# Four slots for split weights, side-by-side first units, finer norm steps, adjacent activation parts and a table by sine in a three-block FP32 transformer kernel

### What does this kernel compute?

```python
def rmsnorm_2(x, g):
    xf = x.astype(jnp.float32)
    y = xf * lax.rsqrt(jnp.mean(xf * xf, axis=-1, keepdims=True) + EPS)
    return (y * g.astype(jnp.float32)).astype(x.dtype)

def swiglu_half(h, w1, w3, w2):
    return 0.5 * ((jax.nn.silu(h @ w1) * (h @ w3)) @ w2)

def second_block(x, ...):
    for l in range(DEPTH_2):
        x = x + swiglu_half(rmsnorm_2(x, g_ffn1[l]), w1_ffn1[l], w3_ffn1[l], w2_ffn1[l])
        h = rmsnorm_2(x, g_mix[l])
        ...                                   # three branches, gated and merged
        x = x + merged.astype(x.dtype) @ w_out[l]
        x = x + swiglu_half(rmsnorm_2(x, g_ffn2[l]), w1_ffn2[l], w3_ffn2[l], w2_ffn2[l])
    return rmsnorm_2(x, g_final)
```

### Which lines change?

`whi` and `wlo` get four slots; the ring of raw buffers stays at three. A split waits for the unit four before, and the last split ahead of a norm moves into the stage. The first two units of a feed-forward stage of the second block are multiplied side by side, activation tile by activation tile. The squares of t=1 and its transposes go in two halves. `h_both` is laid out so that both parts of a tile are adjacent. The S5 table is made in one step: VectorE computes all angles in turns and reduces them, ScalarE takes the sine twice. Loops over feed-forward units are unrolled, and three loads of constants move from GpSimd's queue to ScalarE's.

```diff
-        whi = sb("whi", [P, RING, UW], FR)
-        wlo = sb("wlo", [P, RING, UW], FR)
-        h_both = sb("h_both", [P, 2, KD, TOK], FR)
+        whi = sb("whi", [P, SPLIT, UW], FR)          # SPLIT = 4, RING = 3
+        wlo = sb("wlo", [P, SPLIT, UW], FR)
+        h_both = sb("h_both", [P, KD, 2, TOK], FR)
...
+        def split_act(act, s, l=None):
+            u = unit(s, l) + RING
+            act.wait_ge(S(f"raw_in{u % RING}"), (u // RING + 1) * 16)
+            if u >= SPLIT:
+                act.wait_ge(S("pe_done"), plan.unit_done(*owner(u - SPLIT)))
+            act.activation(whi[:, slot(u), :], raw[:, u % RING, :], ACT.Copy).then_inc(S("hi_done"), 1)
...
-            while s < P:                              # GpSimd: the table by doubling, 7 turns
-                nc.gpsimd.tensor_tensor(a[0], E_c[:, :, 0:s], pc, ALU.mult)
...
+                act.activation(E_s, e_turn, ACT.Sin, scale=float(np.float32(TWO_PI)))
+                step(act.activation(e_near, e_turn, ACT.Abs))
+                act.activation(E_c, e_near, ACT.Sin, scale=-float(np.float32(TWO_PI)), bias=half_pi)\
+                   .then_inc(S("E_ready"), 1)
...
+            def s5_turns():                           # VectorE, right behind norm_split(1)
+                step(tt(e_turn, col("steps", 0, P).unsqueeze(1).to_broadcast([P, ST, P]),
+                        turn_step.unsqueeze(2).to_broadcast([P, ST, P]), ALU.mult))
+                step(ts(e_near, e_turn, MAGIC, ALU.add))
+                step(ts(e_near, e_near, MAGIC, ALU.subtract))
+                step(tt(e_turn, e_turn, e_near, ALU.subtract))
+                ts(e_turn, e_turn, HALF_LOW, ALU.min, -HALF_LOW, ALU.max).then_inc(S("turns"), 1)
...
-                    up_high(k0, 0, 1, n)
-                    up_high(k0 + 1, 1, 1, n)
-                    norm_turn(0, n)
-                    up_high(k0, 0, 0, n)
-                    up_low(k0, 0)
-                    up_high(k0 + 1, 1, 0, n)
-                    up_low(k0 + 1, 1)
+                    first_high(1, n)
+                    turn_0(n)
+                    first_high(0, n)
+                    first_low(k0, 0)
+                    first_low(k0 + 1, 1)
...
+                def first_high(t, n):
+                    for kk in range(KD):
+                        pe.wait_ge(S("h_lo"), splits(n) + ((1 - t) * KD + kk + 1))
+                        for par in range(2):
+                            for half in range(2):
+                                out = pairs[:, 2 * par + half, :].rearrange("p (a t) -> p a t", a=2)
+                                pe.matmul(out[:, :, t * P:(t + 1) * P], w(k0 + par, l, (half * KD + kk) * P, P)[0],
+                                          h_both[:, kk, :, t * P:(t + 1) * P], start=t == 1 and kk == 0, stop=False)
...
-                squares(n, 1, 0, D, 0).then_inc(S("sq_t1"), 1)
+                act.wait_ge(S("x_t1a"), n - 1)
+                squares(n, 1, 0, 512, 0)
+                act.wait_ge(S("x_t1"), n - 1)
+                squares(n, 1, 512, 512, 3).then_inc(S("sq_t1"), 1)
```

More of the change, by code:

```diff
@@ L54 @@
 RING = 3
+SPLIT = 4
 U_MIX1, U_FFN, U_MIX2 = 37, 3 * NI, 30
@@ L84 @@
                ("gq_nope", 1), ("gk_nope", 1), ("gq_rope", DROPE), ("gk_rope", DROPE), ("inv_freq", DROPE // 2),
-               ("lam_re", ST), ("lam_im", ST), ("log_dt", ST), ("conv_b", 2 * NF), ("conv_w", 6 * NF)):
+               ("lam_re", ST), ("lam_im", ST), ("log_dt", ST), ("steps", P), ("conv_b", 2 * NF), ("conv_w", 6 * NF)):
     C1[_n] = (_at, _w)
@@ L166, in norm, with early @@
             small(f"{tag}T{c}", None, layer)
-    def early(after):
+    def early(after, cs):
         if after:
-            for c in range(2):
+            for c in cs:
                 small(f"{after[0]}U{c}", None, after[1])
@@ L185, in ffn @@
             if place == "big":
+                early(after, (0,))
                 small(tag + name + "t0a", None, layer)
-                early(after)
+                early(after, (1,))
             small(tag + name, place, layer)
@@ L196, in mix_job @@
         if j == "wo":
-            early(after)
+            early(after, range(2))
             small(j, "big", layer)
@@ L400, in build_program @@
         btmp = area(XS, 512).rearrange("p (a j c) -> p a j c", a=2, j=ST)
-        e_tmp = [area(GT + 1024 * i, 1024).rearrange("p (j t) -> p j t", j=ST) for i in range(4)]
+        e_turn, e_near = (area(GT + 2048 * i, 2048).rearrange("p (j t) -> p j t", j=ST) for i in range(2))
         kt_x = area(R, 1024).rearrange("p (h t) -> p h t", h=XH)
@@ L435, in slot @@
         def slot(u):
-            return u % RING
+            return u % SPLIT
         def wait(eng, name, v):
@@ L503, in _, with owner, split_dve @@
                 sp.wait_ge(S(f"raw_in{r}"), 16 * len(range(r, U_ALL, RING)))
[L506 to L524, removed]
+        def owner(u):
+            if u < U_BLOCK1:
+                return u, None
+            return (u - U_BLOCK1) % U_LAYER, (u - U_BLOCK1) // U_LAYER
+        def split_act(act, s, l=None):
[4 more added lines that the diff above has]
+            act.activation(whi[:, slot(u), :], raw[:, u % RING, :], ACT.Copy).then_inc(S("hi_done"), 1)
+        def split_dve(dve, s, l=None):
+            u = unit(s, l) + RING
+            dve.wait_ge(S("hi_done"), u + 1)
+            dve.tensor_tensor(wlo[:, slot(u), :], raw[:, u % RING, :], whi[:, slot(u), :].bitcast(F32), ALU.subtract)\
                .then_inc(S("lo_done"), 1)
@@ L546, in _ @@
             norm(1)
[L548 to L551, removed]
-            while s < P:
[L553 to L556, removed]
-                nc.gpsimd.tensor_tensor(a[0], E_c[:, :, 0:s], pc, ALU.mult)
[L558 to L572, removed]
+            rsqrt(rsk, ssk, 8, "kx_msq", 1, "kx_rstd")
             rsqrt(rsq, msx, 8, "p3_read", plan.use("ssq") + 1, "xq_rstd")
@@ L614, in w @@
             def w(k, l, a, n):
-                r = slot(ustat(k, l))
+                r = slot(unit(k, l))
                 return whi[:, r, a:a + n], wlo[:, r, a:a + n]
@@ L625, in bk_from, with unit_in @@
                 return lambda k, lo=0, n=TOK: bk(k0 + k, lo, n)
-            def unit_in(k, l=None, extra=0):
-                pe.wait_ge(S("lo_done"), extra + unit(k, l) + 1)
+            def unit_in(k, l=None):
+                pe.wait_ge(S("lo_done"), unit(k, l) + 1)
             def fin(ins):
@@ L651, in norm_T, with turn, turn_1, turn_0 @@
                 turn(0, range(KD // 2, KD))
[L653 to L665, removed]
-                    return big[:, j // 2, (j % 2) * P:(j % 2 + 1) * P]
[L668 to L673, removed]
+            def turn(t, ks, bank_of, per):
+                for j in ks:
+                    last = pe.transpose(bank_of(j), xs[:, t, j * P:(j + 1) * P], ident)
+                    if j % per == per - 1:
+                        fin(last)
+            def turn_1(half, n):
+                pe.wait_ge(S(f"xs_t1{'ab'[half]}"), n + 1)
+                turn(1, range(4 * half, 4 * half + 4), lambda j: big[:, 2 + half, (j % 4) * P:(j % 4 + 1) * P], 4)
+            def turn_0(n):
+                def bank_of(j):
+                    return big[:, j // 2, (j % 2) * P:(j % 2 + 1) * P]
+                pe.wait_ge(S("xs_t0a"), n + 1)
+                turn(0, range(KD // 2), bank_of, 2)
+                pe.wait_ge(S("xs_t0b"), n + 1)
+                pe.wait_ge(S("h_lo"), splits(n) + KD)
+                turn(0, range(KD // 2, KD), bank_of, 2)
             def fm(k, l, out, moving, K, m, n=None):
@@ L754, in w_out @@
                 fin(part(2, 0, range(4)))
-                part(3, 0, range(2))
-                norm_turn(1, after)
+                part(3, 0, range(1))
+                turn_1(0, after)
+                part(3, 0, range(1, 2))
+                turn_1(1, after)
                 fin(part(3, 0, range(2, 4)))
@@ L762, in ffn, with up_bank_free, up_wide @@
                 s1 = up_sums(l, tag)
-                def up_bank_free(par, i, m=None):
-                    if m is None and i == 0:
+                def up_bank_free(par, i):
+                    if i == 0:
                         wait(pe, ("p0", "p1")[par] + "_read", (ua, ub)[par])
                     else:
[L769 to L775, removed]
+                        pe.wait_ge(S("up_sum"), s1 + (2 * i - 1 + par))
+                def up_wide(k, par, i):
+                    unit_in(k, l)
+                    up_bank_free(par, i)
                     for half in range(2):
@@ L785, in up_wide, with first_low @@
                                 pe.matmul(out[:, 0:TOK], lo, h_hi[:, kk, :], start=False, stop=False)
-                                last = pe.matmul(both, hi, h_both[:, :, kk, :], start=False, stop=True)
+                                last = pe.matmul(out, hi, both, start=False, stop=True)
                     fin(last)
[L789 to L801, removed]
+                def first_high(t, n):
[6 more added lines that the diff above has]
```

(175 more changed lines are left out.)

85 lines of the change are left out of this document (40 added, 45 removed).

### What did one profiled run look like?

One profiled execution on the slowest core, in us unless ns is written; L12 is line 12 of the kernel. 1 busy time (PEld: TensorE's weight loads), 2 busy tenths in 40 slices (PEclk: granted clock), 3 DMA queues, 4 the chain that ended last, 5 costly groups with the idle time before them and its releaser, 6 DMA issues.

```text
span 1712.9 us, 25436 instructions
## 1 busy us (share of the span) xinstructions
PE 1635.8 (95%) x10088; PEld 1453.2 (85%) x10088; DVE 1138.7 (66%) x1463; ACT 801.1 (47%) x931; POOL 109.8 (6%) x124
## 2 busy tenths in 40 slices
PE   6899799989999999999999999999999999999998
PEld 4887678889998888888998888888888999988886
DVE  6779995767777666655456666666666555656665
ACT  6354234455455444455444544454445553445443
POOL 4900100000000000001000000000000020000000
PEclk9989898999999999999999999999999999999999
DMA  6422223354554455544344455545554544445552
GB/s 245 148 74 99 99 99 135 136 202 174 195 177 167 172 196 181 187 172 172 131 171 166 176 197 183 185 149 197 195 186 158 197 148 151 172 157 197 196 186 109
DMA packets 39606, 284.19 MB, mean 166 GB/s; under 512 B 4512, under 2 KB 4512, under 8 KB 5728
## 3 DMA queue, kind: packets, MB, share of 16 engines
q1 hardware_dynamic: 38864, 278.93, 45.3%
q0 software_dynamic: 384, 2.98, 0.5%
q10 hardware_dynamic: 272, 1.05, 0.2%
HBM read 281.89 MB, written 1.05 MB: 165 GB/s over the span
## 4 chain that ended last, share of the span: by engine, by line
PE 81%; DVE 10%; POOL 4%; ACT 3%; issue 2%; DMA 0%; POOLq 0%; DVEq 0%; ACTq 0%
PE pairs L782 15%; PE pairs L610 9%; PE pairs L611 9%; PE pairs L612 9%; PE pairs L783 8%; PE big L610 7%; PE big L611 7%; PE big L612 7%; PE pairs L798 2%; DVE ar L1660 2%; PE pairs L786 2%; DVE wlo L524 2%; PE pairs L785 1%; DVE h_both L1668 1%; PE pairs L806 1%
## 5 line engine op out<-in xcount | busy, mean ns | idle before, releaser
L524 DVE TENSOR_TENSOR wlo<-raw,whi 128x2048 fp32r<-128x2048 f32 x260 | 599.6, 2310 | 284.1 <-ACT whi L516 283.1
L516 ACT ACTIVATE whi<-raw 128x2048 fp32r<-128x2048 f32 x260 | 496.5, 1911 | 267.2 <-PE pairs L612 152.0
L782 PE MATMUL pairs<-h_both,whi 128*128 128x512 f32 x1120 | 401.5, 397 | 0.0
L610 PE MATMUL pairs<-h_both,whi 128*128 128x256 f32 x1160 | 335.7, 289 | 3.4 <-DVE wlo L524 1.8
L611 PE MATMUL pairs<-h_both,whi 128*128 128x256 f32 x1160 | 331.5, 286 | 0.0
L612 PE MATMUL pairs<-h_both,wlo 128*128 128x256 f32 x1160 | 331.1, 285 | 0.0
L783 PE MATMUL pairs<-h_both,wlo 128*128 128x256 f32 x1120 | 314.2, 281 | 0.0
L782 PEld LDWEIGHTS pairs<-h_both,whi 128*128 128x128 f32 x1120 | 210.7, 188 | 44.8
L610 PEld LDWEIGHTS pairs<-h_both,whi 128*128 128x128 f32 x1160 | 226.2, 195 | 12.1 <-issue 8.3
L611 PEld LDWEIGHTS pairs<-h_both,whi 128*128 128x128 f32 x1160 | 226.4, 195 | 0.4
L612 PEld LDWEIGHTS pairs<-h_both,wlo 128*128 128x128 f32 x1160 | 225.9, 195 | 0.0
(11 more groups left out here) (253 smaller groups left out, 2110.6 us busy)
## 6 DMA issues: line engine op xcount, KB each, us to landing
raw<-weights SPq DMA_DIRECT2D x263, 1024.0 KB, 4.8
ar<-consts POOLq DMA_DIRECT2D x1, 2112.0 KB, 8.1
ar<-mem ACTq DMA_DIRECT2D x1, 1024.0 KB, 6.8
x_rows<-x SPq DMA_DIRECT2D x1, 1024.0 KB, 10.5
out<-ar SPq DMA_DIRECT2D x2, 512.0 KB, 2.6
ar<-ssm_bc SPq DMA_DIRECT2D x1, 512.0 KB, 15.0
ar<-g_final POOLq DMA_DIRECT2D x1, 512.0 KB, 4.0
c<-consts SPq DMA_DIRECT2D x1, 504.5 KB, 4.3
```

What stands on the lines that cost most here:

```text
L516: act.activation(whi[:, r, :], raw[:, r, :], ACT.Copy).then_inc(S("hi_done"), 1)
L524: dve.tensor_tensor(wlo[:, r, :], raw[:, r, :], whi[:, r, :].bitcast(F32), ALU.subtract)\
L610: pe.matmul(out, s[0], m[0], start=start, stop=False)
L782: pe.matmul(both, hi, h_both[:, :, kk, :], start=kk == 0, stop=False)
```

### How fast was the old version?

| | before |
|---|---|
| median of 3 runs | 1712.85 us (1711.0 to 1713.1) |
| profiled execution, its own time | 1714.88 us |
| its span | 1712.9 us |
| TensorE matmuls busy | 1635.8 us, 95% |
| VectorE busy | 1138.7 us, 66% |
| ScalarE busy | 801.1 us, 47% |
| GpSimd busy | 109.8 us, 6% |
| mean granted TensorE clock | 0.978 |

### What did the forecast say?

TensorE was taken to bound the feed-forward stages, VectorE the first block up to about 260 us; gains at borders and in the first block summed to 9 + 4 + 0 + 4 = 17 us, so 1696 us, range 1682 to 1709 us.

### Faster or slower?

Change in run time: -1.5%.

The changed kernel takes 1686.59 us in the median of 4 runs (1684.14 to 1692.88) against 1712.97 us before (1711.0 to 1714.81): a ratio of 0.9852, 95% interval 0.982 to 0.9884. Measured a second time, on another occasion, it took 1688.74 us against 1712.07 us (0.9867, interval 0.985 to 0.9883).

What follows compares the result with a forecast made beforehand.

Steps and rivals of the forecast that it cites:

- the four borders into second-block feed-forward stages: Borders into second-block feed-forward stages: side by side, each activation tile feeds four matmuls; 9 us won of some 13.6.
- the other borders and in the branch stages: Three other borders and late splits of the branch stages: 4 us won through finer steps and the fourth slot.
- the table: First block: VectorE no longer held back 9.42 us, but five passes delay the fourth unit some 10 us; they cancel.
- the fourth slot in the first block: At 270 to 300 us and neighbouring units, TensorE idles while splits wait; the slot should give about 4 us.
- the largest term: Four borders into second-block feed-forward stages: 9 us won of some 13.6 us lost.
- The loss at a border: Border at 545 to 573 us: 1.7 us idle and about as much from the clock, 3.4 us in all.
- The clock: Border at 545 to 573 us: a clock of 0.94 loses about as much as the 1.7 us of idle time.
- the two waits that were named: First block: VectorE's 9.42 us behind the table goes; TensorE idles as the fourth unit comes some 10 us later.
- The adjacent layout and the unrolled loops: Layout expected to bring nothing, sixteen matmuls taking 2.08 us either way; unrolled loops worth about nothing.

### Why the prediction held, and which of its terms were wrong

The prediction said 1696 us, 17 us gained: 9 at the four borders into second-block feed-forward stages, 4 at the other borders and in the branch stages, 0 from the table, 4 from the fourth slot in the first block. The time, 1686.59 us, lies in its range of 1682 to 1709 us. The direction holds, and so do two of the three places; the largest term was too small by nearly half, and one term was not there at all. That the sum came near is in part luck: 9 and 4 us were too little by 7.2 and 1.7 us, the other 4 us were too much.

The main cause of the measured outcome is the order of the first two units at the four borders: put alone into the kernel before, it shortened the four second-block feed-forward stages by 13.8 us and the kernel by 11.0 us. With everything else of the change but without it, the four stages were still 10.3 us shorter instead of 16.2, as the rest of the change cures a part that the order cures too, the clock. Taken apart by the runs, the 16.2 us are about 6.7 from the clock, which either cure brings, 5.9 from the order at full clock, and 3.0 from the finer norm steps.

- **The loss at a border was mis-sized.** The prediction counted 1.7 us of idle time and 1.7 us of lower clock a border, 13.6 us at four, and expected 9 of them back. Measured: 16.2 us, more than the whole loss it had counted. The error is in reading "busy" as "at its rate". A 256-column matmul is recorded as lasting 0.28 us, and dense ones start 0.12 us apart. VectorE delivered a tile about every 0.27 us (eight splits in 2.16 us), and the old order went over all tiles with one half of a weight unit before it turned to the next half. So while tiles were arriving TensorE started one matmul per tile, and the records touched each other: full busy time at less than half the rate. The starts show it at full clock, in the changed kernel with the old order put back: the first 32 matmuls of a stage (two units, t=1) took 5.08 us against 3.84 us, the next 32 of `whi` (t=0) about 4.9 us against 3.93 us. That is 2.2 us a border, of which 0.57 us is recorded as idle and some 1.6 us as busy. Side by side a tile feeds four matmuls, 0.48 us of work for 0.27 us of waiting. The Trainium skill, page "Perfetto Trace Analysis", section "Identifying the Most-Contended Engine", warns that the busy share of matmuls is no good measure of how near TensorE is to its limit. This trace agrees: the busy time hid those 1.6 us a border.
- **The clock was sized rightly, its cure was not foreseen.** The mean granted clock was 0.83 over the 10 us of a border before, a loss of 1.7 us, and it is 1.00 after. The first 32 matmuls say the same: 6.60 to 6.91 us at the four borders before against 5.08 us in the same order at full clock, 6.7 us over the four. The full clock came back in every variant of the study: with the order alone (the wait of 0.55 to 0.78 us ahead of the first tile still there, the stream dense), and with everything but the order (no wait ahead of the first tile, the stream still paced, with a gap of 0.57 us in it). Only the wait together with the paced stream had it fall, at all four borders of the kernel before. The Trainium skill, page "TensorE: Matmul & The Clock Gate", section "What's actually happening", says that the gate goes by how busy the engine has been of late. The traces agree in direction: the clock fell where TensorE had waited 0.78 and 0.47 us around four matmuls and went on with a paced stream.
- **The other borders and the branch stages were about right**, 4 us forecast, 5.7 us measured, all of it in the two branch stages and none at the border of the first block's feed-forward stage. With three slots in place of four, and the splits at their old places, 4.3 us were lost there, and with the old, coarse norm steps 2.6 us; the two overlap. Most of it lies within the first 20 us of a branch stage, where TensorE had waited for the tile (0.78 us) and for the low part of the first weights (0.88 us).
- **The table cancels, as forecast**, and by the two waits that were named: VectorE's 9.42 us for GpSimd went, 5.96 us of TensorE waiting for the fourth unit's split came, and both kernels reach the same scan at 124 us. With the old table put back the kernel took 1690.2 against 1688.74 us. The five passes took 8.3 us and the split came 8.5 us later, not 10.
- **The 4 us from the fourth slot in the first block were not there.** Between 270 and 300 us TensorE is busy for 27.69 us at a clock of 0.89, against 27.70 us and 0.89 before. The splits did stand in the chain of waits there, but because ScalarE and VectorE do them in program order ahead of the attention's copies, not because a slot was missing; with four slots the chain is the same, 0.07 us later. The idle time was read rightly, 2.3 us at 0.89; taking a split in the chain for a missing slot is the step that failed.
- **The adjacent layout and the unrolled loops show no gain**, as forecast: inside a feed-forward stage TensorE starts 5.29 matmuls per us (793 in 150 us) against 5.28 before (855 in 162 us). Neither was run alone.

The terms as measured in the first profile are 16.2 + 5.7 + 0 + 0 = 21.9 us, against 17 forecast. The medians differ by 26.4 and 23.3 us. The likely reason is the first block: in one profile of the changed kernel it ended 5.6 us earlier than before, in the other only 0.2 us, and its clock differed with it. Whether the change has a hand in that was not settled: the kernel with the old table had a first block 2.6 us shorter than before, at a clock between the two.

### What carries over to other kernels?

Where a consumer is fed tile by tile, compare the starts of its instructions with its dense rate, not its busy time: a paced matmul stream looks full in every busy column. If the producer delivers a tile more slowly than the consumer uses it up, reorder so that each tile feeds all the work that is ready for it (here two weight units instead of one) before looking for buffers. And a split or copy that stands in the chain of waits is no proof that its buffer is short; look at what stands before it in its engine's program.

### What did the runs show of the hardware that was not expected?

- The clock of TensorE fell at a border only where a wait of 0.55 to 0.78 us ahead of the first tile was followed by a paced stream of matmuls (4 of 4 borders). A wait of 0.21 to 0.78 us ahead of a dense stream (8 borders in two kernels), and a paced stream without the wait ahead of it (4 borders in one), left it at 2.4 GHz. Why it takes the two together stays open.
- Over the first block, where TensorE waits often, the granted clock differed between executions of one program, 0.91 and 0.93, and the end of the block by 5.4 us.
- On VectorE a pass over 128x2048 floats with one tensor source took 1.23 us, one with two took 2.28 or 2.29 us. While GpSimd built the table in the kernel before, splits took from 2.28 up to 3.62 us; in the changed kernel all of the first block's first 120 us took 2.28 or 2.29 us. The slowest one, and its counterpart in the changed kernel:

```profile
74.73 3.62 DVE L524 TENSOR_TENSOR wlo<-raw,whi 128x2048 fp32r<-128x2048 f32 x1 [1.97 <-ACT whi L516]
```

```profile
73.66 2.29 DVE L523 TENSOR_TENSOR wlo<-raw,whi 128x2048 fp32r<-128x2048 f32 x1 [0.70 <-ACT whi L517]
```
